# Values of two heads at a time, tokens on the partitions, in a recurrence on one TensorE

## The chip, the cores and the metric

The kernel runs on one core of a Trainium2 chip, as one launch. The metric is the device time of that launch in microseconds (us). The kernel before takes 1971.8 us, the median of 3 runs.

## The reference, cut to what matters

The program is a two-part transformer: a first block (pooling, stick-breaking attention, cross attention, a feed-forward part), then a gated recurrence (HGRN2), a feed-forward part, a latent attention and another feed-forward part. All of it is float32, with 512 tokens and 1024 features. The change touches the recurrence alone:

```python
q, f, i, g = jnp.split(h @ w_in, 4, axis=-1)           # 8 heads of 128 each
forget = lb + (1.0 - lb) * jax.nn.sigmoid(f)
o = _chunk_gated_recurrence(heads(silu(q)), heads(1 - forget), heads(i), heads(log(forget)))
o = _rmsnorm(o, out_norm) * jax.nn.silu(heads(g))
return o.reshape(B, S, D_MODEL) @ w_out
# the recurrence: S_t = diag(exp(log_f_t)) S_{t-1} + k_t v_t^T ;  o_t = S_t^T q_t
```

`h` is the RMS-normed residual, and `i` holds the values `v`.

## The kernel before

Activations lie with features on the partitions and the 512 tokens along the free dimension. Each float32 product is made of three passes at the faster fp32r type: high weights by high operand, low weights by high operand, high weights by low operand (L229 to L231). A weight unit is a 128x1024 block; 4 slots hold units. SyncE loads a unit, ScalarE (ACT) makes its high part (`high`, L204), GpSimd (POOL) subtracts to get the low part in two halves (L3168, L3169), and TensorE (PE) uses it. A unit is made high only when the unit four places ahead has been used.

A projection of one head (`f`, `q`, `v` or `g`) is one unit: 8 blocks by 3 passes, 24 matmuls with 128x128 weights as the stationary operand and 512 tokens moving. The RMS factor is applied per token afterwards, on VectorE (DVE), by `dve_scaled` (L403).

The eight heads run one after the other, and the order on each engine is written out by hand: `pe_head`, `act_head`, `dve_head`, with own versions for the first and last head. Within a head PE does: `pe_attend` of the head before (L1794, L1797); level 0 of the decayed products (`pe_level`, L1837); the `f` tile of the next head; the transposes of `v` to tokens (`pe_to_tokens`, L423); levels 1 and 2; decayed keys to tokens (L423 again); the sum of squares of the head before (L299); the `q` tile; half of the `g` tile; levels 3 and 4; `pe_states` (L1871); the rest of `g`; half of the next `v` tile; `pe_near` (the last level, L1837); the rest of `v`.

For each level DVE makes distances (L2179, L2180), ACT takes the exponential, DVE multiplies (`dve_factors`, L2189), PE forms the pairs, and DVE keeps a part of them under a mask (L2226; L2210 for the near level). A state is copied by ACT (L2120) and updated twice by DVE (L2313). `pe_attend(i)` waits for the next `q`, the values, the second state update and the kept near level. `v` takes this way: PE tile, scaling on DVE (`dve_v`), four 128x128 transposes on PE, a copy on ACT (`act_value_tokens`, L2066).

Of the kernel before, what the change touches and what calls it, by code (L numbers as in the profile page):

```python
# [7 lines left out]
P = 128  # L8
# [1867 lines left out]
def pe_head(m, t, i):
# [12 lines left out]
    def g_tile(quarters):  # L1889
        if i:  # L1890
            t.wait_ge(*m.V.at("hgrn", "g", i - 1))
        pe_tile(m, t, ("hgrn", "g", i), m.gb(3), m.nh, m.nl, quarters)

    def v_tile(quarters):
        t.wait_ge(*m.A.at("hgrn", "vtok", i))
        pe_tile(m, t, ("hgrn", "v", i + 1), m.gb(2), m.nh, m.nl, quarters)

    if i == 0:
        pe_first_head(m, t, g_tile, f_tile, q_tile, v_tile)
        return  # L1900
# [6 lines left out]
    t.wait_ge(*m.V.at("hgrn", "v", i))  # L1907
    pe_to_tokens(m, t, ("hgrn", "vtok", i), m.gb(2), x.vt, TB)
# [7 lines left out]
    q_tile(range(4))  # L1916
    g_tile((0, 1))
    pe_level(m, t, i, 3)
    pe_level(m, t, i, 4)
    pe_states(m, t, i)  # L1920
    g_tile((2, 3))
    v_tile((0, 1))
    pe_near(m, t, i)
    v_tile((2, 3))


def pe_first_head(m, t, g_tile, f_tile, q_tile, v_tile):

    g_tile(range(4))
    f_tile()  # L1930
    q_tile((0,))
    pe_level(m, t, 0, 0)
    t.wait_ge(*m.V.at("hgrn", "v", 0))
    pe_to_tokens(m, t, ("hgrn", "vtok", 0), m.gb(2), Head(m).vt, TB)
    pe_level(m, t, 0, 1)
    q_tile((1,))
    pe_level(m, t, 0, 2)
    q_tile((2, 3))
    pe_decayed_keys(m, t, 0)
# [28 lines left out]
def pe_project_step(m, t, kb):  # L1968

    t.wait_ge(*m.V.at("hgrn", "low_out", kb))  # L1970
    if kb == 0:
        t.wait_ge(*m.A.at("hgrn", "o", KD - 2))
        t.wait_ge(*m.A.at("hgrn", "vtok", KD - 1))
    pe_wide(m, t, kb, [("ffn1", "projected", j) for j in range(WIDE)], m.bigr[:, 0:8 * TILE], m.bigr[:, 8 * TILE:16 * TILE])


def pe_recurrence(m, t):
    pe_norm_start(m, t, "hgrn", [("hgrn", "f", 0), ("hgrn", "q", 0), ("hgrn", "v", 0)])
# [84 lines left out]
def act_value_tokens(m, s, i):  # L2063

    s.wait_ge(*m.T.at("hgrn", "vtok", i))
    s.op.activation(Head(m, i).vtok, m.gb(2), ACT.Copy).then_inc(*m.A.mark("hgrn", "vtok", i))  # L2066


def act_head(m, s, i):
    x = Head(m, i)  # L2070
    last = i == KD - 1
    u = unit_of(m, "hgrn", "g", i) - (2 if 0 < i < KD - 1 else 0)

    if last:
        high_to(m, s, u + WIDE)
    if i:
        act_attend(m, s, i - 1)
        s.wait_ge(*m.V.at("hgrn", "state", i - 1, 2))
    s.tables(LOGEXP)
    s.wait_ge(*m.V.at("hgrn", "cum", i))  # L2080
    s.op.activation(x.eg[:, P:], x.cum[:, P:], ACT.Exp).then_inc(*m.A.mark("hgrn", "eg", i))
    if last:
        act_value_tokens(m, s, i)
    act_decays(m, s, i, 2)
    high_to(m, s, u + (2 if i else 3))
# [5 lines left out]
    if not last:  # L2091
        act_value_tokens(m, s, i)
    if i == 0:
        act_first_head_end(m, s, u)
        return
    if last:
        act_last_head_end(m, s, u)
        return
    act_sigmoid(m, s, i + 1)
    high_to(m, s, u + 3)  # L2100
    act_decays(m, s, i, 4)
    act_head_rstd(m, s, i - 1)
    act_log(m, s, i + 1)
    high_to(m, s, u + 4)
    act_decayed_keys(m, s, i)
    act_silu(m, s, "q", i + 1, Head(m, i + 1).qs)
    act_silu(m, s, "g", i - 1, x.sg)
    s.tables(LOGEXP)
    act_near(m, s, i)
    act_high_out(m, s, i - 1)  # L2110
    act_first_state(m, s, i)
    act_decays(m, s, i + 1, 0)
    high_to(m, s, u + 5)
# [9 lines left out]
def act_first_head_end(m, s, u):  # L2123

    act_sigmoid(m, s, 1)
    act_decays(m, s, 0, 4)
    act_near(m, s, 0)
    act_decayed_keys(m, s, 0)
    act_log(m, s, 1)
    act_silu(m, s, "q", 1, Head(m, 1).qs)  # L2130
    act_first_state(m, s, 0)
    high_to(m, s, u + 4)
    s.tables(LOGEXP)
    act_decays(m, s, 1, 0)
    high_to(m, s, u + 5)
    act_decays(m, s, 1, 1)
# [15 lines left out]
def act_recurrence(m, s):  # L2152
# [4 lines left out]
    high_to(m, s, unit_of(m, "hgrn", "g", 0) + 3)  # L2157
# [108 lines left out]
def dve_v(m, v, i):  # L2266
    v.wait_ge(*m.U.at("hgrn", "v", i))
    if i:
        v.wait_ge(*m.T.at("hgrn", "vtok", i - 1))
    dve_scaled(m, v, Head(m).vt, m.gb(2)).then_inc(*m.V.mark("hgrn", "v", i))  # L2270


def dve_g(m, v, i):
# [3 lines left out]
    dve_scaled(m, v, Head(m).sg, m.gb(3)).then_inc(*m.V.mark("hgrn", "g", i))  # L2277
# [47 lines left out]
def dve_head(m, v, i):  # L2325
# [4 lines left out]
    if i:  # L2330
        dve_v(m, v, i)
# [53 lines left out]

def dve_first_head_end(m, v):
# [22 lines left out]
    dve_g(m, v, 0)  # L2409
# [28 lines left out]
def dve_recurrence(m, v):  # L2438
# [3 lines left out]
    dve_v(m, v, 0)  # L2442
# [766 lines left out]
def weight_units(w):  # L3209
# [37 lines left out]
    q, f, v, g = ([tile(hgrn, part * D + h * P) for h in range(KD)] for part in range(4))  # L3247
# [145 lines left out]
```

## Time and profile before

| | |
|---|---|
| median of 3 runs | 1971.8 us (1971.5 to 1971.82) |
| the profiled execution | 1971.57 us, of which the instructions span 1969.8 us |
| granted TensorE clock, mean | 0.999 |
| PE busy | 1957.3 us, 99% of the span |
| DVE, ACT, POOL busy | 964.6, 942.6, 856.2 us |
| the recurrence | about 780 to 1025 us of the span |

Matmuls overlap, so a busy PE is not a PE at its peak: the distance between the starts of two matmuls tells what one costs. PEld is the load of the stationary operand, which overlaps with PE.

### The profile page before, as it was taken

The numbers are of one execution on the slowest core, as the hardware profiler recorded it, in microseconds if no ns is written. First come the engines' busy times: TensorE is split into PE (matmuls) and PEld (weight loads), VectorE is DVE, ScalarE is ACT, GpSimd is POOL, SyncE is SP. The second block draws the span as 40 slices with busy tenths as digits, with TensorE's granted clock in tenths as the row PEclk, the third lists the DMA queues.
The fourth block names the chain that finished last, engine by engine and source line by source line (L and its number), as shares of the span: only waits on it lengthen the run. The fifth ranks groups of instructions, "written<-read, shape, count | busy, mean of one in ns | idle before, by whom it ended". The sixth has DMA issues, their size and how long they took to land.

```text
span 1969.8 us, 25450 instructions
## 1 busy us (share of the span) xinstructions
PE 1957.3 (99%) x10343; PEld 1598.2 (81%) x10343; DVE 964.6 (49%) x1472; ACT 942.6 (48%) x1361; POOL 856.2 (43%) x668
## 2 busy tenths in 40 slices
PE   9999999999999999999999999999999999999999
PEld 7788888878888887778888888888877788888887
DVE  6645553254301324898874652254269646522551
ACT  6666663343223233777664543244368645422441
POOL 2344334535544553445335544444432255444443
PEclk9999999999999999999999999999999999999999
DMA  7132223323333332222223333332211223333331
GB/s 264 54 96 75 75 76 97 93 72 103 96 104 91 101 101 75 59 82 76 76 65 97 107 97 106 90 98 92 80 52 30 87 86 112 98 102 95 98 97 64
DMA packets 51812, 178.17 MB, mean 90 GB/s; under 512 B 5744, under 2 KB 8944, under 8 KB 51568
## 3 DMA queue, kind: packets, MB, share of 16 engines
q1 hardware_dynamic: 51696, 176.54, 29.6%
q8 instruction: 82, 1.34, 0.3%
q14 instruction: 34, 0.28, 0.0%
HBM read 174.42 MB, written 2.10 MB: 90 GB/s over the span
## 4 chain that ended last, share of the span: by engine, by line
PE 94%; DVE 4%; ACT 1%; POOL 0%; DMA 0%; issue 0%; SPq 0%; DVEq 0%; ACTq 0%; POOLq 0%
PE ps_gemm L229 25%; PE ps_gemm L231 24%; PE ps_gemm L230 24%; PE ps_attend L229 4%; PE ps_attend L231 4%; PE ps_attend L230 4%; PE ps_attend L1837 1%; PE ps_attend L2935 1%; PE ps_attend L946 0%; PE ps_attend L931 0%; PE ps_attend L2860 0%; PE ps_attend L2913 0%; PE ps_attend L934 0%; DVE residual L1348 0%; PE ps_attend L286 0%; DVE scratch L1345 0%
## 5 line engine op out<-in xcount | busy, mean ns | idle before, releaser
L3168 POOL TENSOR_TENSOR weights_low<-weights_raw,weights_high 128x512 fp32r<-128x512 f32 (+1 forms) x330 | 424.2, 1285 | 1068.5 <-ACT weights_high L204 1068.2
L229 PE MATMUL ps_gemm<-normed_high,weights_high 128*128 128x512 f32 x1665 | 655.6, 394 | 3.4 <-DVE normed_low L1370 2.7
L231 PE MATMUL ps_gemm<-normed_low,weights_high 128*128 128x512 f32 x1665 | 647.2, 389 | 0.0
L230 PE MATMUL ps_gemm<-normed_high,weights_low 128*128 128x512 f32 x1665 | 647.0, 389 | 0.0
L204 ACT ACTIVATE weights_high<-weights_raw 128x1024 fp32r<-128x1024 f32 (+1 forms) x339 | 338.5, 1006 | 442.8 <-PE ps_attend L231 215.3
L3169 POOL TENSOR_TENSOR weights_low<-weights_raw,weights_high 128x512 fp32r<-128x512 f32 (+1 forms) x330 | 442.4, 1341 | 0.0
L229 PEld LDWEIGHTS ps_gemm<-normed_high,weights_high 128*128 128x128 f32 x1665 | 313.3, 188 | 73.2 <-DVE normed_low L1370 4.3
L231 PEld LDWEIGHTS ps_gemm<-normed_low,weights_high 128*128 128x128 f32 x1665 | 313.4, 188 | 65.2
L230 PEld LDWEIGHTS ps_gemm<-normed_high,weights_low 128*128 128x128 f32 x1665 | 313.5, 188 | 63.8 <-issue 1.9
L229 PE MATMUL ps_gemm<-operands_high_low,weights_high 128*128 128x512 f32 (+1 forms) x552 | 216.0, 391 | 1.3 <-DVE scratch L2763 1.0
L231 PE MATMUL ps_gemm<-operands_high_low,weights_high 128*128 128x512 f32 (+1 forms) x552 | 214.2, 388 | 0.0
L230 PE MATMUL ps_gemm<-operands_high_low,weights_low 128*128 128x512 f32 (+1 forms) x552 | 214.1, 388 | 0.0
L403 DVE TENSOR_TENSOR scratch<-ps_gemm,rstd 128x512 f32<-128x512 f32 x89 | 60.8, 688 | 227.2 <-PE ps_gemm L231 202.4
L403 DVE TENSOR_TENSOR squares<-ps_gemm,rstd 128x512 f32<-128x512 f32 x106 | 73.1, 690 | 159.4 <-PE ps_gemm L231 128.6
L1540 ACT ACTIVATE ps_attend<-squares,parameters 128x512 f32<-128x512 f32 x88 | 68.9, 783 | 170.1 <-DVE squares L403 170.1
L229 PE MATMUL ps_attend<-operands_high_low,weights_high 128*128 128x512 f32 (+1 forms) x336 | 127.5, 380 | 0.6 <-DVE operands_high_low L322 0.4
L231 PE MATMUL ps_attend<-operands_high_low,weights_high 128*128 128x512 f32 (+1 forms) x336 | 126.4, 376 | 0.0
L230 PE MATMUL ps_attend<-operands_high_low,weights_low 128*128 128x512 f32 (+1 forms) x336 | 126.4, 376 | 0.0
L229 PEld LDWEIGHTS ps_gemm<-operands_high_low,weights_high 128*128 128x128 f32 x552 | 103.7, 188 | 23.5 <-DVE scratch L2763 1.4
L231 PEld LDWEIGHTS ps_gemm<-operands_high_low,weights_high 128*128 128x128 f32 x552 | 103.7, 188 | 21.4
L230 PEld LDWEIGHTS ps_gemm<-operands_high_low,weights_low 128*128 128x128 f32 x552 | 103.7, 188 | 21.0 <-issue 0.2
L1600 DVE SCALAR_TENSOR_TENSOR ps_attend<-squares,parameters,ps_attend 128x511 f32<-128x511 f32 x88 | 66.4, 755 | 76.0 <-ACT ps_attend L1540 76.0
(388 smaller groups left out, 2112.0 us busy)
## 6 DMA issues: line engine op xcount, KB each, us to landing
weights_raw<-weights_full SPq DMA_DIRECT2D x317, 512.0 KB, 3.6
weights_raw<-weights_short SPq DMA_DIRECT2D x24, 128.0 KB, 2.0
residual<-x_tiles SPq DMA_DIRECT2D x4, 512.0 KB, 7.1
out_tiles<-residual SPq DMA_DIRECT2D x8, 256.0 KB, 2.1
parameters<-params SPq DMA_DIRECT2D x1, 1495.5 KB, 9.1
scratch<-memory_tiles SPq DMA_DIRECT2D x2, 256.0 KB, 4.8
scratch<-memory_tiles SPq DMA_DIRECT2D x1, 512.0 KB, 6.1
scratch<-positions SPq DMA_DIRECT2D x1, 256.0 KB, 8.5
```

The lines of the kernel that those rows point to most:

```text
L204: s.op.activation(m.wh[:, j * UNIT:j * UNIT + w], m.raw[:, j * UNIT:j * UNIT + w], ACT.Copy).then_inc(m.s_hi, 1)
L229: t.op.matmul(out, m.wh[:, c:c + P], xh, start=start and n == 0, stop=False, skip_group_check=True)
L230: t.op.matmul(out, m.wl[:, c:c + P], xh, start=False, stop=False, skip_group_check=True)
L231: ins = t.op.matmul(out, m.wh[:, c:c + P], xl, start=False, stop=stop and n == len(pairs) - 1, skip_group_check=True)
L403: return v.op.tensor_tensor(dst, ps, m.rstd[:, 0:dst.shape[1]], ALU.mult)
L1540: s.op.activation(y, m.sq_tile(half), ACT.Identity, bias=m.col(f"conv_b{n - 1}", c), scale=m.col(f"conv_w{n - 1}", 88 + c)).then_inc(*m.A. ...
L1600: v.op.scalar_tensor_tensor(out=y[:, 1:S], in0=u[:, 0:S - 1], scalar=w(1), in1=y[:, 1:S], op0=ALU.mult, op1=ALU.add).then_inc(*m.V.mark(st ...
L1837: ins = t.op.matmul(m.ab(bank)[r:r + n, cols], left[:, rows], right[:, cols], start=c == 0, stop=c == S - P, skip_group_check=True)
L2935: ins = t.op.matmul(m.ab(3, w, kb * P), x.values[4 * (h // 4) + kb][:, h % 4 * P:(h % 4 + 1) * P], x.pt[:, ZOFF[kb]:ZOFF[kb] + w], start=k ...
L3168: g.op.tensor_tensor(m.wl[:, a], m.raw[:, a], m.wh[:, a].bitcast(F32), ALU.subtract)
L3169: g.op.tensor_tensor(m.wl[:, b], m.raw[:, b], m.wh[:, b].bitcast(F32), ALU.subtract).then_inc(m.s_lo, 1)
```

## The change

The weights of the values of heads 2p and 2p+1 lie in two new units, one for each half of the 1024 input features, each with 4 blocks of 128x256. Values are now made as blocks: 128 tokens of the normed residual are the stationary operand, and 256 columns of weights (two heads) move. A block is 8 by 3 = 24 matmuls, and four blocks make the values of two heads with tokens on the partitions. The four transposes of each head, `dve_v` and the copy of 512 columns are gone. The RMS factor of a token is now one number per partition: `pe_norm_columns` turns it with four matmuls of one column, and ACT applies it as it copies a block (16 copies of 128x256 in place of 8 of 128x512).

Even and odd heads get different orders on all three engines. An odd head has blocks 0 and 1 of the next pair, an even head blocks 2 and 3 of its own. The first head has all four blocks of its pair, and its `g` tile moves into the start of the stage, where `v` was. Of the first head's functions the diff below shows what is new and what stays, not what is taken out.

```diff
+def pe_values_block(m, t, p, c, ahead, parts=(0, 1)):
+    out = values_bank(m, p, c)[:, c % 2 * 2 * P:(c % 2 + 1) * 2 * P]
...
+    for part in parts:
+        base = take_unit(m, t, ahead + part)
+        for kb in range(4 * part, 4 * part + 4):
+            hi, lo = (x[:, kb * TILE + c * P:kb * TILE + (c + 1) * P] for x in (m.nh, m.nl))
+            w = slice(base + kb % 4 * 2 * P, base + (kb % 4 + 1) * 2 * P)
+            t.op.matmul(out, hi, m.wh[:, w], start=kb == 0 and (c % 2 == 0 or p == 0 and c == TB - 1), stop=False, skip_group_check=True)
+            t.op.matmul(out, lo, m.wh[:, w], start=False, stop=False, skip_group_check=True)
+            ins = t.op.matmul(out, hi, m.wl[:, w], start=False, stop=kb == KD - 1, skip_group_check=True)
...
+def pe_norm_columns(m, t):
+    t.wait_ge(*m.A.at("hgrn", "rstd"))
+    for c in range(TB):
+        ins = t.op.matmul(m.ab(1)[:, c:c + 1], m.rstd[:, c * P:(c + 1) * P], m.col("ident", 0, 1), start=c == 0,
+                          stop=c == TB - 1, skip_group_check=True)
...
 def pe_head(m, t, i):
...
-    t.wait_ge(*m.V.at("hgrn", "v", i))
-    pe_to_tokens(m, t, ("hgrn", "vtok", i), m.gb(2), x.vt, TB)
...
+    if i % 2:
+        q_tile(range(4))
+        g_tile((0, 1))
+        pe_level(m, t, i, 3)
+        pe_level(m, t, i, 4)
+        pe_states(m, t, i)
+        g_tile((2, 3))
+        pe_values_block(m, t, (i + 1) // 2, 0, 1)
+        pe_near(m, t, i)
+        pe_values_block(m, t, (i + 1) // 2, 1, 1)
+    else:
+        pe_values_block(m, t, i // 2, 2, 0)
+        pe_values_block(m, t, i // 2, 3, 0)
+        q_tile((0, 1))
+        pe_level(m, t, i, 3)
+        pe_level(m, t, i, 4)
+        pe_states(m, t, i)
+        q_tile((2, 3))
+        pe_near(m, t, i)
+        g_tile(range(4))
...
+def pe_first_head(m, t, f_tile, q_tile):
     f_tile()
+    pe_norm_columns(m, t)
+    q_tile((0, 1))
+    pe_values_block(m, t, 0, 0, 1)
+    q_tile((2,))
     pe_level(m, t, 0, 0)
     pe_level(m, t, 0, 1)
+    q_tile((3,))
+    pe_values_block(m, t, 0, 1, 0, (0,))
     pe_level(m, t, 0, 2)
+    pe_values_block(m, t, 0, 1, 0, (1,))
     pe_decayed_keys(m, t, 0)
+    pe_values_block(m, t, 0, 2, 0)
     pe_level(m, t, 0, 3)
+    pe_values_block(m, t, 0, 3, 0, (0,))
+    pe_level(m, t, 0, 4)
+    pe_values_block(m, t, 0, 3, 0, (1,))
     pe_states(m, t, 0)
     pe_near(m, t, 0)
...
+def act_first_head_end(m, s):
...
     act_silu(m, s, "q", 1, Head(m, 1).qs)
+    act_values_block(m, s, 0, 3)
     act_first_state(m, s, 0)
-    high_to(m, s, u + 4)
+    high_to(m, s, unit_of(m, "hgrn", "f", 2))
...
+def dve_even_head_end(m, v, i):
...
+    dve_state(m, v, i, 1)
+    dve_state(m, v, i, 2)
+    dve_q(m, v, i + 1)
+    dve_level_there(m, v, i, LAST)
+    dve_distances(m, v, i + 1, 0)
+    dve_keep_near(m, v, i)
+    dve_distances(m, v, i + 1, 1)
+    dve_g(m, v, i)
...
-    full += [f[0], q[0], v[0], g[0], f[1], q[1], v[1]]
+    full += [f[0], q[0], g[0], f[1], q[1], pair(0, 0), pair(0, 1)]
     for h in range(1, KD - 1):
-        full += [f[h + 1], q[h + 1], g[h], v[h + 1]]
+        full += [f[h + 1]] + ([] if h % 2 else [pair(h // 2, 0), pair(h // 2, 1)]) + [q[h + 1], g[h]]
```

In an odd head ACT makes three units high in one run (`f` of head i+2, then the two halves of the next pair), in an even head `g` and `f` apart from each other; `q` of head i+2 follows at the end of both. In an even head the exponentials and factors of the near level come earlier in ACT's and DVE's order.

## Rows read from the trace of the kernel before

**Rows 1.** The page: span, and busy time of each engine.

```profile
span 1969.8 us, 25450 instructions
PE 1957.3 (99%) x10343; PEld 1598.2 (81%) x10343; DVE 964.6 (49%) x1472; ACT 942.6 (48%) x1361; POOL 856.2 (43%) x668
```

**Rows 2.** Head 3 as a window: length, PE, PEld, DVE, ACT, POOL busy.

```profile
889.30:917.72 28.42, 28.42 (x287) 23.34 (x286) 24.99 (x44) 19.75 (x32) 12.34 (x9) 1.00 0.26 75
```

**Rows 3.** Waits of PE in the recurrence: total us, times, longest us.

```profile
PE ps_attend L1837 <- DVE scratch L2204: 0.6, 1, 0.6
PE ps_attend L423 <- DVE scratch L2305: 0.3, 1, 0.3
PE ps_attend L1837 <- DVE scratch L2189: 0.2, 1, 0.2
```

**Rows 4.** Timeline of PE, head 2: start us, busy us, instruction.

```profile
866.82 0.39 PE L231 MATMUL ps_gemm<-normed_low,weights_high 128*128 128x512 f32 x1
...
867.58 0.41 PE L1837 MATMUL ps_attend<-parameters 128*32 128x32 f32 x13
...
877.05 0.39 PE L231 MATMUL ps_gemm<-normed_low,weights_high 128*128 128x512 f32 x1
877.37 0.42 PE L1837 MATMUL ps_attend<-squares 128*32 128x32 f32 x27
```

**Rows 5.** Timeline of PE, 24 products of 512 columns, then 20 of 256.

```profile
807.71 0.39 PE L229 MATMUL ps_attend<-normed_high,weights_high 128*128 128x512 f32 x1
...
813.14 0.39 PE L229 MATMUL ps_gemm<-normed_high,weights_high 128*128 128x512 f32 x1
...
18.00 0.28 PE L230 MATMUL ps_attend<-operands_high_low,weights_low 128*128 128x256 f32 x1
...
20.41 0.40 PE L229 MATMUL ps_gemm<-normed_high,weights_high 128*128 128x512 f32 x1
```

**Rows 6.** Timeline of PE, head 0 into head 1.

```profile
815.47 0.66 PE L423 MATMUL ps_gemm<-parameters,scratch 128*128 128x128 f32 x4
816.06 0.45 PE L1837 MATMUL ps_attend<-squares 128*32 128x32 f32 x16
...
827.70 0.46 PE L1837 MATMUL ps_attend<-squares 128*32 128x32 f32 x32
...
829.59 1.05 PE L1794 MATMUL ps_gemm<-scratch 128*128 128x128 f32 x8
830.48 0.83 PE L1797 MATMUL ps_gemm<-scratch 128*128 128x128 f32 x6
831.07 0.48 PE L229 MATMUL ps_gemm<-normed_high,weights_high 128*128 128x512 f32 x1
```

**Rows 7.** Timeline of ACT, end of head 0.

```profile
825.83 0.28 ACT L2120 ACTIVATE scratch<-ps_attend 128x128 f32<-128x128 f32 x1 [0.42 <-PE ps_attend L1871]
826.01 1.05 ACT L204 ACTIVATE weights_high<-weights_raw 128x1024 fp32r<-128x1024 f32 x1
```

**Rows 8.** Timeline of POOL, second halves of two units.

```profile
828.52 1.29 POOL L3169 TENSOR_TENSOR weights_low<-weights_raw,weights_high 128x512 fp32r<-128x512 f32 x1
...
888.16 1.27 POOL L3169 TENSOR_TENSOR weights_low<-weights_raw,weights_high 128x512 fp32r<-128x512 f32 x1
```

**Rows 9.** Timeline of DVE, end of head 0, then head 2 into head 3.

```profile
827.86 0.72 DVE L2313 SCALAR_TENSOR_TENSOR scratch<-scratch,ps_attend 128x128 f32<-128x128 f32 x2
...
828.56 0.74 DVE L2210 COPY_PREDICATED scratch<-parameters,ps_attend 128x512 f32<-128x512 uint32 x1
...
886.37 0.69 DVE L2189 TENSOR_TENSOR squares<-squares,scratch 128x512 f32<-128x512 f32 x1
887.85 0.69 DVE L403 TENSOR_TENSOR scratch<-ps_gemm,rstd 128x512 f32<-128x512 f32 x1 [0.79 <-PE ps_gemm L231]
888.46 1.52 DVE L2189 TENSOR_TENSOR squares<-squares,scratch 128x512 f32<-128x512 f32 x1
```

**Rows 10.** Timeline of PE, level 0 of head 3.

```profile
889.30 0.64 PE L1837 MATMUL ps_attend<-squares 128*32 128x64 f32 x16
```

More of the change, by code:

```diff
@@ new lines, in pe_values_block @@
+def pe_values_block(m, t, p, c, ahead, parts=(0, 1)):
+    out = values_bank(m, p, c)[:, c % 2 * 2 * P:(c % 2 + 1) * 2 * P]
+    if p == 0 and c == 2:
+        t.wait_ge(*m.V.at("hgrn", "g", 0))
+    elif c > 1:
+        t.wait_ge(*m.A.at("hgrn", "values", p, 1))
+    elif p == 0:
+        t.wait_ge(*m.V.at("hgrn", "residual", WIDE))
+    else:
+        t.wait_ge(*m.A.at("hgrn", "values", p - 1, 3))
+    for part in parts:
[6 more added lines that the diff above has]
+            ins = t.op.matmul(out, hi, m.wl[:, w], start=False, stop=kb == KD - 1, skip_group_check=True)
+        if c == TB - 1:
+            ins.then_inc(*m.U.mark("hgrn", "v", 2 * p + part))
+        elif part:
+            ins.then_inc(*m.T.mark("hgrn", "values", p, c))
+    if c == TB - 1 and 1 in parts:
+        t.unit += 2
@@ L2060, in act_decayed_keys, with act_norm_columns, act_values_block @@
     s.op.activation(Head(m, i).kbt, m.ab(2, 3 * P), ACT.Copy).then_inc(*m.A.mark("hgrn", "decayed_keys", i))
-def act_value_tokens(m, s, i):
-    s.wait_ge(*m.T.at("hgrn", "vtok", i))
-    s.op.activation(Head(m, i).vtok, m.gb(2), ACT.Copy).then_inc(*m.A.mark("hgrn", "vtok", i))
+def act_norm_columns(m, s):
+    s.wait_ge(*m.T.at("hgrn", "norm_columns"))
+    s.op.activation(m.small[:, 40:44], m.ab(1, TB), ACT.Copy).then_inc(*m.A.mark("hgrn", "norm_columns"))
+def act_values_block(m, s, p, c):
+    by_head = lambda ap: ap.rearrange("p (h d) -> p h d", h=2)
+    if p:
+        s.wait_ge(*m.T.at("hgrn", "out", 2 * p - 1))
+    if c < 2:
+        s.wait_ge(*m.T.at("hgrn", "values", p, 1))
+    elif p == 0 and c == 2:
+        s.wait_ge(*m.T.at("hgrn", "values", 0, 2))
+    else:
+        s.wait_ge(*m.U.at("hgrn", "v", 2 * p + 1))
+    s.wait_ge(*m.A.at("hgrn", "norm_columns"))
+    s.op.activation(by_head(Head(m).values)[:, :, c * P:(c + 1) * P],
+                    by_head(values_bank(m, p, c)[:, c % 2 * 2 * P:(c % 2 + 1) * 2 * P]), ACT.Identity,
+                    scale=m.small[:, 40 + c:41 + c]).then_inc(*m.A.mark("hgrn", "values", p, c))
 def act_head(m, s, i):
     x = Head(m, i)
-    last = i == KD - 1
-    u = unit_of(m, "hgrn", "g", i) - (2 if 0 < i < KD - 1 else 0)
+    last, odd = i == KD - 1, i % 2
+    unit = lambda name, h: unit_of(m, "hgrn", name, h)
     if last:
-        high_to(m, s, u + WIDE)
+        high_to(m, s, unit("g", i) + WIDE)
     if i:
@@ L2078, in act_head @@
         s.wait_ge(*m.V.at("hgrn", "state", i - 1, 2))
+    if i and not odd:
+        act_values_block(m, s, i // 2, 0)
+        act_values_block(m, s, i // 2, 1)
     s.tables(LOGEXP)
@@ L2081, in act_head @@
     s.op.activation(x.eg[:, P:], x.cum[:, P:], ACT.Exp).then_inc(*m.A.mark("hgrn", "eg", i))
-    if last:
-        act_value_tokens(m, s, i)
     act_decays(m, s, i, 2)
-    high_to(m, s, u + (2 if i else 3))
+    if odd and not last:
+        high_to(m, s, unit("g", i))
     for c in range(TB - 1):
@@ L3246, in weight_units @@
     hgrn = w["hgrn_w_in_2"][0]
-    q, f, v, g = ([tile(hgrn, part * D + h * P) for h in range(KD)] for part in range(4))
-    full += [f[0], q[0], v[0], g[0], f[1], q[1], v[1]]
+    q, f, g = ([tile(hgrn, part * D + h * P) for h in range(KD)] for part in (0, 1, 3))
+    pair = lambda p, part: tile(hgrn[part * D // 2:(part + 1) * D // 2], 2 * D + 2 * p * P, 2 * P)
+    full += [f[0], q[0], g[0], f[1], q[1], pair(0, 0), pair(0, 1)]
     for h in range(1, KD - 1):
-        full += [f[h + 1], q[h + 1], g[h], v[h + 1]]
+        full += [f[h + 1]] + ([] if h % 2 else [pair(h // 2, 0), pair(h // 2, 1)]) + [q[h + 1], g[h]]
     full.append(g[KD - 1])
```

129 lines of the change are left out of this document (69 added, 60 removed).

## The prediction, as put on record before the change was run

> **What bounds the kernel now.** I read the page first: PE is busy for 99% of the span, and DVE, ACT and POOL for about half [rows 1]. So time is gained where PE has less to do, or waits less. Next the recurrence head by head: head 3 is one window of 28.42 us, heads 2 to 6 are alike, PE fills all of it, and DVE is busy for 24.99 us [rows 2]. The reader should see two things in that window: PE sets the pace, and DVE has only 3.4 us of slack, some of it in fixed places. Third, the waits of PE: in the whole recurrence three that count here, 0.6 (near level of head 1), 0.3 (decayed keys of head 1) and 0.2 us (level 0 of head 0), 1.1 us together [rows 3]; from head 2 on there are none. Last the timeline of PE, for what one instruction costs, and of DVE, ACT and POOL, for what is ready when. The busy time of a matmul is not its price: 512 columns show 0.39 us, but 24 of them start within 813.14 - 807.71 = 5.43 us, 0.226 each [rows 5].
>
> **A, the transposes.** In head 2 the last product before the transposes starts at 866.82 and level 1 at 867.58, 0.76 us; where levels follow products directly it is 877.37 - 877.05 = 0.32 [rows 4]. The difference, 0.44 us, leaves PE in heads 1 to 7. In head 0 the transposes stand between levels 0 and 1 and take 816.06 - 815.47 = 0.59 [rows 6]. Sum: 7 x 0.44 + 0.59 = 3.7 us less.
>
> **B, the blocks.** PE gets 16 blocks of 24 matmuls with 256 columns for 8 tiles of 24 with 512: the same columns, but twice as many loads of the stationary operand. Products of 256 columns exist at the start of the program: 20 within 20.41 - 18.00 = 2.41 us, 0.1205 each [rows 5], a little more than half of 0.226. A block: 24 x 0.1205 = 2.89 us, half a tile 12 x 0.226 = 2.72, so 16 x 0.17 = 2.8 us more. Lower bound 0 (exactly half). I take 2.8; nothing in those rows differs but which operand is stationary. The Trainium skill (TensorE: Matmul & The Clock Gate, Back-to-back issue gap) gives columns / 2.4 + 2.5 ns between two matmuls at full clock. An estimate from that page: 109 ns for 256 and 216 for 512, so 16 x (24 x 0.1092 - 12 x 0.2158) = 0.5 us in place of 2.8. The rows are dearer than the page at both sizes, and the measurement decides.
>
> **C, the RMS columns.** Four float32 matmuls with 128x128 weights and one column. The trace has none of that shape. The nearest are the four transposes, 0.59 us with the change of kind [rows 6], and the four matmuls of 128 columns in the attention of head 0, 830.48 - 829.59 = 0.89 [rows 6]. Bounds 0.5 and 0.9; I take 0.7.
>
> **What leaves or joins other engines costs nothing by itself.** DVE loses a scaling of 0.69 us per head [rows 9] and a wait for the `v` tile before it. ACT gives 8 copies of 512 columns for 16 of 256, perhaps 2 us more in all: it is busy for 19.75 of 28.42 us [rows 2], and each copy waits behind work that PE finished before. If that cover were gone, 0.4 us per copy would show. The units are as many and as large as before, so the loads move the same bytes.
>
> **D, old waits.** The three waits of 1.1 us [rows 3] go: PE comes 0.5 us later to level 0 of head 0 (C less A), and head 1 is delayed by the next part.
>
> **E, head 0 into head 1: a new wait.** Before, a quarter of `v` lies between the near level and the attention: near starts at 827.70, attention at 829.59 [rows 6]. After, the states, near and attention follow each other with nothing between. With near starting at N, the states end at about N. ACT copies the first state (0.28 [rows 7]), DVE updates twice (0.72 [rows 9]), and only behind that in DVE's order stands the near mask (0.74 [rows 9]); with some 0.1 us of hand-over, attention can start at N + 1.85. PE has finished near at N + 0.4. The wait is 1.45 us. Behind it the first unit of head 1 is late too. Its high part stands behind the state copy on ACT, as before, but the state now comes later: high part N + 1.35 (1.05 us [rows 7]), then two halves on POOL of 1.3 to 1.4 us [rows 8], N + 4.15. PE wants it after the attention, 831.07 - 829.59 = 1.48 us later [rows 6], at N + 3.3. Another 0.85 us. Together 2.3 us. Bounds: 0.9 (only the near mask waited for, the unit in time) and 3.
>
> **F, even head into odd head: a race.** In an even head the `g` tile is the last work before the attention, and DVE scales it (`dve_g`) before the factors of the next head's level 0. In the place of `dve_g` the trace has the `v` scaling: 887.85, next instruction at 888.46, level 0 at 889.30 [rows 9, 10]. A factor takes 0.69 us alone, but 1.52 where it starts under a POOL half [rows 9], and POOL is in one from 888.16 to 889.43 [rows 8]. So level 0's factors end at 889.15 or at 889.98, while PE wants them at about 889.15 (0.44 less by A, two blocks more by B). The price lies between 0 and 0.85 for each of heads 3, 5 and 7; I take half, 3 x 0.43 = 1.3 us. The Trainium skill (SBUF — State Buffer, Who interferes with whom) says that DVE and GpSimd share a pair of ports under an exclusive lock. The two factor rows fit that: same instruction, 0.69 and 1.52 us.
>
> **Sum.** -3.7 + 2.8 + 0.7 - 1.1 + 2.3 + 1.3 = +2.3 us on the profiled execution's own 1971.57 us, 1973.9. That run lies 0.23 us under the median of the runs, so the forecast for the median is 1974.1 us, and the rivals below are set against the median too.
>
> **Rivals.**
> *The work saved shows.* F costs nothing, E its lower bound, the rest as above: -3.7 + 2.8 + 0.7 - 1.1 + 0.9 = -0.4, 1971.4 us. For it: DVE loses an instruction in each head, and POOL may be done earlier. Against: E is a chain of durations that all stand in rows. Chance 0.25.
> *Cheap blocks, faster.* 256 columns cost exactly half of 512, and E and F nothing: -3.7 + 0 + 0.5 - 1.1 = -4.3, 1967.5 us. It decides only if all three come true together in one way: the load of the stationary operand hidden as well as behind 512 columns. By the page's formula named under B it would be 0.5 us dearer. Against: 20 products in a row at 0.1205. Chance 0.06.
> *Odd heads starve, slower.* Three units in a row go through POOL in an odd head (f, then both halves of a pair). Each unit takes two halves, at least 2.6 us [rows 8], DVE's factors and products stretch by 0.83 us when they meet one [rows 9], and the second half of the pair is wanted in the block just before the near level. If unit or near factors come 1.5 us late in heads 1, 3 and 5, that is 4.5 us more, 1978.6 us. It decides from about 0.5 us a head, since the forecast is 1.6 us from the bound above. For it: DVE's 3.4 us of slack. Against: the near level comes at the end of the head, and 0.69 us of scaling are gone. Chance 0.19.
> The forecast itself has chance 0.5, with a range of its own of 1971.8 to 1976.
>
> **How the numbers follow.** A change of 0.2%, 3.9 us, is about what a measurement of this kernel tells from none: 1967.9 to 1975.7. Faster than that only in the second rival: 0.06. Slower: the third rival, and a small part of the forecast's upper end: 0.2. The same: 0.74. With all bounds added the sum runs from -3.7 + 0 + 0.5 - 1.1 + 0.9 = -3.4 to -3.7 + 2.8 + 0.9 + 3 + 2.6 = +5.6 with the old waits kept. The range is 1969.5 to 1977.5: it leaves out the second rival and the far half of the third.
>
> **What will show it.** A: no L423 into ps_gemm; levels 1 and 2 begin 0.32 us after a product's start. B: 24 matmuls of a block in 2.7 to 2.9 us. C: a group of one-column matmuls, 0.5 to 0.9 us. E: a wait of PE at L1794 of some 1.5 us for DVE at the near mask, and one at the first product of head 1 for POOL. F: waits of PE at level 0 of heads 3, 5, 7 for DVE's factors. The prediction is wrong if heads 2 to 6 in pairs are shorter or longer than 56.8 us by more than 1 us, or if head 0 into head 1 shows no wait.

## The result, and the profile after

The changed kernel takes 1977.71 us, the median of 7 runs (1977.58 to 1979.3); the kernel before, run beside it, 1971.8 us (1971.5 to 1973.15). The ratio is 1.0029, 95% interval 1.002 to 1.0039: slower by 5.9 us. The forecast was 1974.1, with a range that ended at 1977.5. The profiled execution took 1977.71 us, with a span of 1975.8. Runs of one kernel can differ by some 2 us, the longer ones at a mean granted TensorE clock of 0.998 or 0.999 and most of the shorter ones at 1.000, and one run of e10, of 2413 us at 0.759, is left out below.

The page of the changed kernel, which answers to [rows 1]:

```profile
span 1975.8 us, 25766 instructions
PE 1956.8 (99%) x10511; PEld 1605.1 (81%) x10511; DVE 964.5 (49%) x1458; ACT 944.8 (48%) x1370; POOL 858.6 (43%) x668
```

PE is busy for as long as before, in a span that is 6.0 us longer: the time went into waits. The recurrence in four windows tells where: from its first product to the first product of head 1, to level 0 of head 2, to level 0 of head 7, and to the sum of squares behind the last product. Columns: stretch, length, busy time of PE, PEld, DVE, ACT, POOL, granted clock, DMA share, GB/s. First the kernel before:

```profile
781.33:831.07 49.74, 48.36 (x371) 37.94 (x371) 43.52 (x73) 36.10 (x58) 19.53 (x14) 1.00 0.18 50
831.07:860.89 29.82, 28.84 (x288) 23.15 (x286) 28.98 (x48) 21.15 (x35) 14.47 (x10) 1.00 0.28 87
860.89:1002.88 141.99, 141.99 (x1426) 116.70 (x1425) 125.19 (x216) 100.77 (x162) 63.88 (x41) 1.00 0.25 75
1002.88:1025.32 22.44, 22.44 (x259) 18.28 (x259) 17.71 (x32) 14.15 (x25) 9.00 (x7) 1.00 0.32 95
```

The changed kernel:

```profile
781.48:833.86 52.38, 49.27 (x422) 41.42 (x423) 44.02 (x70) 36.98 (x60) 19.52 (x14) 1.00 0.15 46
833.86:865.41 31.55, 28.93 (x305) 24.25 (x306) 29.66 (x47) 22.21 (x35) 18.35 (x12) 1.00 0.34 102
865.41:1007.86 142.45, 141.56 (x1526) 120.71 (x1526) 122.88 (x205) 101.19 (x168) 61.80 (x39) 1.00 0.24 72
1007.86:1031.15 23.29, 22.05 (x255) 17.88 (x255) 18.56 (x32) 14.00 (x25) 9.88 (x7) 1.00 0.28 91
```

The lengths differ by +2.64, +1.73, +0.46 and +0.85, in all 5.7 us. Head 1 is the odd one: PE has no more to do in it, and DVE is busy for 29.66 of 31.55 us, the least slack of the four. The waits of PE in the changed recurrence, against [rows 3] (total us, times, longest us):

```profile
PE ps_gemm L1803 <- DVE scratch L2297: 1.5, 1, 1.5
PE ps_attend L1846 <- DVE parameters L2276: 1.5, 2, 1.2
PE ps_attend L1846 <- DVE squares L2276: 1.5, 3, 0.9
PE ps_gemm L1958 <- POOL weights_low L3277: 0.8, 1, 0.8
...
PE ps_attend L423 <- DVE scratch L2385: 0.5, 1, 0.5
PE ps_attend L1846 <- DVE scratch L2291: 0.5, 1, 0.5
PE ps_gemm L229 <- POOL weights_low L3277: 0.4, 1, 0.4
```

The timeline of PE places them. Here head 0 into head 1 (against [rows 6]) and then levels and decayed keys of head 1, the second half of the pair's unit, its near level, and head 7's level 2; in brackets the wait and who ended it:

```profile
829.64 0.46 PE L1846 MATMUL ps_attend<-squares 128*32 128x32 f32 x32
831.63 1.13 PE L1803 MATMUL ps_gemm<-scratch 128*128 128x128 f32 x8 [1.53 <-DVE scratch L2297]
...
833.86 0.47 PE L229 MATMUL ps_gemm<-normed_high,weights_high 128*128 128x512 f32 x1 [0.43 <-POOL weights_low L3277]
...
841.62 0.46 PE L1846 MATMUL ps_attend<-squares 128*32 128x32 f32 x32 [0.88 <-DVE squares L2276]
842.56 0.55 PE L423 MATMUL ps_attend<-parameters,scratch 128*128 128x128 f32 x3 [0.48 <-DVE scratch L2385]
...
858.27 0.35 PE L1958 MATMUL ps_gemm<-weights_high,normed_high 128*128 128x256 f32 x1 [0.80 <-POOL weights_low L3277]
...
860.39 0.46 PE L1846 MATMUL ps_attend<-squares,scratch 128*32 128x32 f32 x32 [0.45 <-DVE scratch L2291]
...
1015.80 0.46 PE L1846 MATMUL ps_attend<-parameters 128*32 128x32 f32 x32 [1.24 <-DVE parameters L2276]
```

The first two waits were forecast. The five in heads 1 and 7 were not (two of them stood in head 1 before, and D took them for gone). What stands before them is seen in the timelines of DVE and then of POOL at the start of head 1:

```profile
831.37 1.22 DVE L2266 TENSOR_TENSOR parameters<-scratch 128x256 f32<-128x256 f32 x1
832.52 1.49 DVE L2267 TENSOR_TENSOR parameters<-scratch 128x256 f32<-128x256 f32 x1
833.92 0.41 DVE L2266 TENSOR_TENSOR scratch<-scratch 128x256 f32<-128x256 f32 x1
...
836.17 1.36 DVE L2276 TENSOR_TENSOR scratch<-scratch 128x512 f32<-128x512 f32 x1 [0.78 <-ACT scratch L2073]
837.45 1.51 DVE L2266 TENSOR_TENSOR squares<-scratch 128x256 f32<-128x256 f32 x1
```

```profile
831.04 1.27 POOL L3276 TENSOR_TENSOR weights_low<-weights_raw,weights_high 128x512 fp32r<-128x512 f32 x1 [20.18 <-ACT weights_high L204]
832.27 1.45 POOL L3277 TENSOR_TENSOR weights_low<-weights_raw,weights_high 128x512 fp32r<-128x512 f32 x1
835.70 1.28 POOL L3276 TENSOR_TENSOR weights_low<-weights_raw,weights_high 128x512 fp32r<-128x512 f32 x1 [1.98 <-ACT weights_high L204]
836.93 1.75 POOL L3277 TENSOR_TENSOR weights_low<-weights_raw,weights_high 128x512 fp32r<-128x512 f32 x1
```

POOL stood idle for 20.18 us. Then its unit (`f` of head 2) came just before DVE began the distances of head 1, which take 0.41 us alone and 1.22 and 1.49 here; the next unit (`q`) falls on a factor and a distance. Four of these five DVE rows are stretched, by 3.6 us together.

The rest came as forecast. Between the RMS columns and the next tile there are 0.81 us, a block of 24 matmuls takes 814.41 - 811.53 = 2.88 us, and the transposes are gone. The timeline of PE:

```profile
807.86 0.95 PE L1973 MATMUL ps_attend<-parameters,rstd 128*128 128x1 f32 x8
808.67 0.49 PE L229 MATMUL ps_gemm<-normed_high,weights_high 128*128 128x512 f32 x1
...
811.53 0.28 PE L1958 MATMUL ps_gemm<-weights_high,normed_high 128*128 128x256 f32 x1
...
814.41 0.40 PE L229 MATMUL ps_gemm<-normed_high,weights_high 128*128 128x512 f32 x1
```

### The profile page after: what moved, and what is told of

Same layout as the page of the kernel before. It is cut to its first block, busy times and chain, and to the rows that moved or that the text cites. A ratio compares the mean times of both kernels' runs of the same rounds, so it can differ in the third digit from the quotient of the medians.

```text
span 1975.8 us, 25766 instructions
## 1 busy us (share of the span) xinstructions
PE 1956.8 (99%) x10511; PEld 1605.1 (81%) x10511; DVE 964.5 (49%) x1458; ACT 944.8 (48%) x1370; POOL 858.6 (43%) x668
## 4 chain that ended last, share of the span: by engine, by line
PE 93%; DVE 4%; ACT 1%; POOL 0%; issue 0%; DMA 0%; SPq 0%; DVEq 0%; ACTq 0%; POOLq 0%
PE ps_gemm L229 24%; PE ps_gemm L231 24%; PE ps_gemm L230 24%; PE ps_attend L229 4%; PE ps_attend L231 4%; PE ps_attend L230 4%; PE ps_attend L1846 1%; PE ps_gemm L1958 1%; PE ps_attend L3043 1%; PE ps_gemm L1960 1%; PE ps_gemm L1959 1%; PE ps_attend L946 0%; PE ps_attend L931 0%; PE ps_attend L2968 0%; ACT weights_high L204 0%; PE ps_attend L3021 0%
## 5 line engine op out<-in xcount | busy, mean ns | idle before, releaser
L229 PE MATMUL ps_gemm<-normed_high,weights_high 128*128 128x512 f32 (+1 forms) x1601 | 629.0, 393 | 4.9 <-DVE normed_low L1370 3.9
L231 PE MATMUL ps_gemm<-normed_low,weights_high 128*128 128x512 f32 (+1 forms) x1601 | 621.5, 388 | 0.0
L230 PE MATMUL ps_gemm<-normed_high,weights_low 128*128 128x512 f32 (+1 forms) x1601 | 621.3, 388 | 0.0
L229 PEld LDWEIGHTS ps_gemm<-normed_high,weights_high 128*128 128x128 f32 x1601 | 300.6, 188 | 72.2 <-DVE normed_low L1370 5.5
L231 PEld LDWEIGHTS ps_gemm<-normed_low,weights_high 128*128 128x128 f32 x1601 | 300.6, 188 | 62.7
L230 PEld LDWEIGHTS ps_gemm<-normed_high,weights_low 128*128 128x128 f32 x1601 | 300.7, 188 | 61.3 <-issue 1.7
L403 DVE TENSOR_TENSOR scratch<-ps_gemm,rstd 128x512 f32<-128x512 f32 x81 | 55.4, 689 | 228.3 <-PE ps_gemm L231 203.8
```

The costliest lines, as they stand in the source:

```text
L229: t.op.matmul(out, m.wh[:, c:c + P], xh, start=start and n == 0, stop=False, skip_group_check=True)
L230: t.op.matmul(out, m.wl[:, c:c + P], xh, start=False, stop=False, skip_group_check=True)
L231: ins = t.op.matmul(out, m.wh[:, c:c + P], xl, start=False, stop=stop and n == len(pairs) - 1, skip_group_check=True)
L403: return v.op.tensor_tensor(dst, ps, m.rstd[:, 0:dst.shape[1]], ALU.mult)
```

## The experiments

Lengths of the four windows in the profiled execution, taken at the same points in each kernel, the time of that execution, and the median of the kernel's runs (the kernel before ran beside each group of them at 1971.7 to 1972.2 us):

| kernel | head 0 | head 1 | heads 2 to 6 | head 7 | profiled | median |
|---|---|---|---|---|---|---|
| before | 49.74 | 29.82 | 141.99 | 22.44 | 1971.6 | 1971.8 |
| changed | 52.38 | 31.55 | 142.45 | 23.29 | 1977.7 | 1977.7 |
| e1 unit early | 51.75 | 30.33 | 142.41 | 23.31 | 1975.8 | 1976.1 |
| e3 g behind | 52.37 | 31.54 | 141.40 | 22.31 | 1975.6 | 1976.2 |
| e4 decays first | 51.71 | 30.52 | 142.45 | 23.27 | 1976.1 | 1977.7 |
| e8 three units early | 54.07 | 28.46 | 141.35 | 22.34 | 1974.1 | 1974.3 |
| e10 two units | 54.71 | 29.69 | 142.00 | 22.32 | 1976.6 | 1975.9 |
| e12 lows cut | 51.74 | 28.47 | 142.49 | 23.30 | 1974.0 | 1974.0 |
| e13 lows cut, g behind | 51.74 | 28.47 | 142.59 | 22.34 | 1973.2 | 1972.3 |
| b1 before, unit late | 50.09 | 30.63 | 141.99 | 22.41 | 1972.9 | 1975.4 |
| b2 before, lows cut | 49.79 | 28.59 | 141.95 | 22.36 | 1970.6 | 1970.6 |

**Theory.** Two orders cost the time. POOL's low halves fall on DVE's work in head 1, because the first head's end moved and its units are made in other places than DVE can bear; and the scaling of `g` at the end of even heads comes ahead of the factors of the next head. **Rivals:** three units in a row in odd heads are too much; or head 1 is late just because the first head ends late; or the blocks cost more than their count.

**e1: one unit made earlier.** In `act_first_head_end`:

```diff
     act_near(m, s, 0)
+    high_to(m, s, unit_of(m, "hgrn", "f", 2))
...
     act_first_state(m, s, 0)
-    high_to(m, s, unit_of(m, "hgrn", "f", 2))
```

> The changed kernel with one ACT instruction moved: the high part of head 2's f unit is made at the beginning of the first head's end (behind the near level's exponentials) and no longer behind the copy of the first state. Theory (the late unit: POOL works on it at 831.0 to 833.7, just under DVE's distances of head 1, and PE waits for it, so head 1 starts late on DVE and stays late): PE's 0.43 us at the first product goes, the distances of head 1 take 0.42 us each, level 2 and the decayed keys of head 1 wait at most 0.3 us, the second half of the pair's unit and the near level no longer wait; 2 to 3 us less than the changed kernel, 1975.0 us. Rival (the three units in a row in an odd head are what delays head 1, the first head's end has little to do with it): only the 0.43 us go, the waits of 0.88, 0.80 and 0.45 us in head 1 stay, 1977.2 us.

Measured 1976.08 us (ratio to before 1.0022, 1.0013 to 1.0031). That is 1.6 us less than the changed kernel. Head 0 became 0.63 us shorter (the wait for the unit) and head 1 1.22, more than the rival allows; but the waits of 0.8 us for the pair's unit and 0.5 at the near level stayed. The theory held for the start of head 1 and missed its end.

**e2: half of the f tile ahead of the attention.** e1, and in `pe_head`:

```diff
-    pe_attend(m, t, i - 1)
     if i == 1:
         f_tile((0, 1))
+    pe_attend(m, t, i - 1)
```

> e1 and one thing more: PE takes the first half of head 2's f tile between the near level and the attention of head 0, so that products fill the 1.5 us in which the attention waits for the near mask. Theory: no wait at the attention, but the updates, the near mask and the distances of head 1 follow the states on DVE as before, so that level 2 of head 1 is what waits now, 1.5 to 2.3 us; 0 to 0.5 us less than e1, 1974.7 us. Rival (PE's wait at the attention is itself the price): the 1.5 us are won in full, 1973.5 us.

Measured 1975.93 us (1.0012 to 1.0029): nothing won over e1. The wait at the attention is gone, and level 2 (1.22 us) and the decayed keys of head 1 (2.62) wait in its place in the profiled execution (1977.95 us), as the theory said and longer. DVE sets the pace there, not PE.

**e3: scaling of g behind the factors.** `dve_g(i)` leaves the end of `dve_even_head_end`, and in `dve_head`:

```diff
     dve_factors(m, v, i, 0)
+    if i > 2 and i % 2:
+        dve_g(m, v, i - 1)
     dve_factors(m, v, i, 1)
```

> The changed kernel with the scaling of g of heads 2, 4 and 6 moved behind the factors of level 0 of heads 3, 5 and 7. Theory (race of the even head's last scaling with level 0, and in head 7 the 0.69 us that it and POOL add to the factors of levels 1 and 2): the waits of 0.31 to 0.35 us at level 0 of heads 3, 5 and 7 go, and level 2 of head 7 waits 0.6 us or less in place of 1.24; 1.0 to 2.0 us less, 1976.2 us. Rival (level 0 is late because DVE is late as a whole in odd heads): the waits come back at level 1 or 2 of heads 3, 5 and 7, the time stays within 0.4 us of 1977.7.

Measured 1976.18 us (1.0012 to 1.0031), 1.5 less than the changed kernel: 1.05 us in heads 2 to 6 and 0.98 in head 7, and nothing in heads 0 and 1. No wait is left at level 0 of heads 3, 5 and 7 or at level 2 of head 7: one move takes both. It is not safe everywhere: in the profiles of e6, e9, e10, e11 and e13, which have the same move, PE waits 0.55 or 0.56 us at the decayed keys of head 3, head 5 or both, where POOL meets DVE's products for them.

**b1: the kernel before with one unit late.** In its `act_first_head_end`:

```diff
     act_first_state(m, s, 0)
+    s.tables(LOGEXP)
     high_to(m, s, u + 4)
-    s.tables(LOGEXP)
```

> The kernel before with only the high part of head 2's f unit moved behind the table load on ACT, some 1.3 us later, at the end of head 0. No block, no new order of heads is in it. Theory (the late unit alone delays head 1 on DVE): POOL works at 828.4 to 831.1, DVE's distances of head 1 stretch to 1.2 to 1.5 us each, and head 1 waits at level 1 or 2 and at the decayed keys for 0.8 to 1.5 us more than before: 1972.6 to 1973.3 us. Rival (blocks or units of pairs are needed for the loss in head 1): the distances may stretch, but PE waits no more than before, 1971.8 us.

The runs lie between 1972.3 and 1977.2 us, median 1975.42, ratio 1.0003 to 1.0021; the profiled one took 1972.91. In it, head 0 is 0.35 us longer and head 1 0.81, with these waits of PE where the kernel before has [rows 3]:

```profile
PE ps_attend L1837 <- DVE scratch L2204: 0.7, 1, 0.7
PE ps_attend L1837 <- DVE squares L2189: 0.5, 1, 0.5
PE ps_attend L423 <- DVE scratch L2305: 0.5, 1, 0.5
```

A unit that comes some 1.3 us late makes head 1 of the old kernel late as well, without any block. The median lies above that profile because of the clock: the granted one was 0.998 or 0.999 wherever the time was 1975.4 us or more, and 1.000 below 1973.5. In which stretch it fell no profile shows.

**e4: both exponentials ahead of the next unit.** e1, and:

```diff
     act_decays(m, s, 1, 0)
+    act_decays(m, s, 1, 1)
     high_to(m, s, unit_of(m, "hgrn", "q", 2))
-    act_decays(m, s, 1, 1)
```

> e1 and one thing more: at the end of the first head ACT makes both exponentials for levels 0 and 1 of head 1 before the high part of the q unit, which stood between them. In e1 the factors of level 1 wait 0.77 us for the second exponential and then run under POOL's half (1.36 us). Theory (DVE is late in head 1 because of the first head's end, and all waits of head 1 hang on that): DVE is 1.5 to 2 us earlier, and with it go not only the waits at level 2 (0.3) and the decayed keys (0.3) but also those 18 us later, 0.80 us for the second half of the pair's unit, whose high part stands on ACT behind a logarithm that waits for DVE, and 0.5 us for the near factors: 1.3 to 1.9 us less than e1, 1974.2 us. Rival (three units in a row are too much for POOL in head 1 whatever DVE does): 0.80 and 0.5 us stay, 0.6 us less than e1, 1975.2 us.

Measured 1977.65 us (1.0017 to 1.0039), in the profiled execution 1976.13: not better than e1 (1976.08 and 1975.78). The waits of 0.80 and 0.5 us at the end of head 1 are gone, as the theory wanted, but level 2 now waits 1.4 us and head 1 is 0.19 longer. DVE was early, so ACT was, so POOL was, and POOL's next two units hit DVE's next work (timeline of DVE in e4):

```profile
834.84 1.52 DVE L2266 TENSOR_TENSOR squares<-scratch 128x256 f32<-128x256 f32 x1
836.28 1.51 DVE L2267 TENSOR_TENSOR squares<-scratch 128x256 f32<-128x256 f32 x1
...
838.10 1.67 DVE L2402 TENSOR_TENSOR operands_high_low<-sum_of_squares,operands_high_low 128x512 fp32r<-128x512 f32 x1
839.69 1.75 DVE L2276 TENSOR_TENSOR squares<-squares,scratch 128x512 f32<-128x512 f32 x1
```

**e5 and e6: the moves together.** e5 is e4 with e3's move. e6 is e5 with the second half of the last block behind the near level on PE, and the copy of the first state ahead of that block's copy on ACT.

> e4 and e3 together. Theory (the two losses lie in different heads and add up): no wait of PE in the recurrence but the 1.5 us at the attention of head 0; 1.6 to 2.1 us less than e4, 1972.3 us. Rival (DVE is full in head 3 and on, so that what is won in head 1 is given back): within 0.5 us of the better of e3 and e4.

> e5 and one thing more: in head 0 the second half of the last block stands behind the states and the near level and no longer ahead of them, and ACT copies the first state before that block's columns. Theory (near to attention is a chain of the mask on DVE behind the updates, and what PE has in between counts): attention waits 0.3 to 0.8 us in place of 1.5; 0.7 to 1.2 us less than e5, 1971.3 us. Rival (the copy of the last block on ACT, or near factors, take the place of the mask): the wait moves to near or stays at 1.2 us or more, within 0.3 us of e5.

Measured 1973.89 (1.0004 to 1.0022) and 1974.26 us (1.0005 to 1.0022). In e5 e3's gain adds up with what is won in head 1, so its rival falls; but its theory missed too, since level 2 of head 1 still waits 1.35 us and the decayed keys 0.48. e6 halves the wait at the attention to 0.8 us and loses that again, at level 2 of head 1 (1.75) and at the decayed keys of head 5 (0.55).

**e7: the same stationary operand twice in a row.** In `pe_values_block` the products `lo` by `wh` and `hi` by `wl` change places.

> The changed kernel with the second and third matmul of each triple in the blocks exchanged, so that the two that share the high half as stationary operand follow each other. It asks what the blocks' 2.8 us are made of. Theory (some 13 ns between any two matmuls, 120.5 ns for 256 columns as 226 for 512, whatever is loaded): 24 matmuls still start within 2.87 us, the time stays within 0.3 us of the changed kernel, 1977.7 us. Rival (the load of another stationary operand is what costs): a third of the loads is spared, up to 8 x 13 ns in each of 16 blocks, 1.7 us less, 1976.0 us.

Measured 1977.71 us (1.0021 to 1.0049), the windows within 0.03 us of the changed kernel's, as the theory has it. But the order spares no load: both profiles count 10511 of them (PEld), and in the blocks of e7 the same block of `normed_high` is loaded twice in a row. So the rival's condition did not come about. A load of the operand that is already there costs as much as a new one; whether the 0.16 us of a block beyond half a tile belong to the loads or to the matmuls stays open.

**e8 and e9: three units into the first head.** e8 is e3 with the high parts of `f` (behind the sigmoid), `q` (behind the near exponentials) and `g` (behind the silu) in `act_first_head_end`. e9 adds the moves of e2 and e6 (with e6's order of copies on ACT).

> e3, and all three units that head 1 opens with (f, q and g) get their high part within the first head, where POOL stands idle for 20 us: f behind the sigmoid, q behind the near exponentials, g behind the silu. In e4 to e6 level 2 of head 1 waited longer the earlier DVE was, since ACT's next high parts came earlier too. Theory (what head 1 loses is DVE under POOL's halves: in e5 distances of level 3, 1.5 us twice, the squares' low part 1.7 and factors of level 2 1.75, some 4 us more than alone): those four take 0.42, 0.42, 0.7 and 0.7 us, PE waits in head 1 for 0.3 us at most, and only the 1.5 us at the attention of head 0 stay; 1.5 to 2 us less than e5, 1972.1 us. Rival (DVE and ACT in head 1 are too long by themselves, POOL is not needed for it): level 2 and the decayed keys still wait 1 us or more, within 0.5 us of e5, 1973.8 us.

> e8 with the two moves on PE together: the second half of the last block behind the near level (e6), and the first half of head 2's f tile ahead of the attention (e2). Theory (with POOL out of DVE's way, PE's wait at the attention can be filled, as it could not in e2): no wait at the attention, none over 0.5 us in head 1, 1.0 to 1.7 us less than e8, 1970.8 us, so 1 us under the kernel before. Rival (the filled wait appears at level 2 of head 1, as in e2): within 0.5 us of e8.

Measured 1974.26 (1.0004 to 1.0023) and 1974.46 us (1.0005 to 1.0023). In head 1 the theory held: the four DVE instructions take 0.42, 0.42, 0.68 and 0.68 us, PE waits nowhere in it, and it shrinks from e4's 30.52 to 28.46 us (both in e8). But POOL now met DVE in head 0, and the gain was lost there, at the near mask and level 4. Neither theory's time came. e9 still waits 1.57 us at level 4, 0.77 at the near level, and twice at decayed keys. The waits of PE in e8:

```profile
PE ps_gemm L1803 <- DVE scratch L2298: 2.3, 1, 2.3
PE ps_attend L1846 <- DVE scratch L2277: 1.6, 1, 1.6
```

**e10 and e11: two units together.** e3 with the high parts of `f` and `q` behind the near exponentials of head 0; e11 adds the moves of e9.

> e3, and two units of head 1 (f and q) get their high part together behind the near exponentials of head 0; that of g stays in head 1. In e8 the f unit behind the sigmoid put POOL on the factors of level 3 and the scalings of head 0 (3.6 us more on DVE), and level 4 and the near mask of head 0 waited for that. Theory (POOL costs nothing where DVE has slack, and that is behind 824 us in head 0): level 4 of head 0 does not wait, the attention waits 1.5 to 1.8 us, level 2 and the decayed keys of head 1 together at most 1 us; 0.5 to 1.5 us less than e5 and e8, 1973.0 us. Rival (any place in head 0 or 1 costs DVE the same, the loss only moves): within 0.5 us of e5 and e8, 1974.0 us.

> e10 with the two moves on PE of e9 (second half of the last block behind the near level, first half of head 2's f tile ahead of the attention). Theory: no wait at the attention of head 0, level 2 and decayed keys of head 1 wait 0.5 to 1.5 us, heads 3 and 5 up to 0.6 us each at the decayed keys as in e9; 0.5 to 1.5 us less than e10, 1972.0 us, which is the kernel before. Rival (as in e2, the wait goes to level 2 in full): within 0.4 us of e10.

e10: 1975.87 us (1.0008 to 1.0027), worse than e5: the two units fell on the near factors and the scan, and the attention waited 2.63 us for the near mask. The theory's claim of slack there was wrong. e11: 1972.92 us (0.9996 to 1.0013), the best of the changed kernels that do all the work, within 0.2% of the kernel before and not ahead of it.

**e12, e13, b2: POOL's work cut, every instruction in its place.** The cut is in `gpsimd_program`, e13 has e3's move with it, and b2 is the kernel before with the cut alone; the low parts of three units are computed only in 8 of each half's 512 columns:

```diff
+        if u in [unit_of(m, "hgrn", *x) for x in (("f", 2), ("q", 2), ("g", 1))]:
+            a, b = (slice(x.start, x.start + 8) for x in (a, b))
```

> The changed kernel with all instructions in their places, but POOL computes only 8 columns of each half of three units, f of head 2, q of head 2 and g of head 1; the rest of their low parts is left as it was in the buffer. Theory (DVE under POOL's halves is what makes head 1 late): the distances, factors and products of head 1 that took 1.2 to 1.75 us take 0.42 to 0.7, the unit is there when PE wants it, and PE waits no more at level 2, the decayed keys, the pair's unit and the near level of head 1; only the 1.5 us at the attention stay: 3 to 4 us less than the changed kernel, 1974.2 us. Rival (head 1 is late because the first head ends late, POOL has little part in it): only the wait for the unit goes, 0.7 us less, 1977.0 us.

> e12 with the move of the scaling of g (e3). Theory (what is left is the sum of the transposes, the blocks, the RMS columns and the wait at the attention, -3.7 + 2.9 + 0.8 + 1.5, without the race and the follow-on in head 1): 1.5 to 2.1 us less than e12, 1972.5 us, within 1 us of the kernel before. Rival (the blocks cost somewhere else too): 1973.5 us or more.

> The kernel before with the same cut: 8 columns of each half of the same three units. Theory (there POOL's halves fall beside DVE's work on the path, except at the decayed keys): 0.3 to 0.8 us less than the kernel before, 1971.2 us. Rival (POOL's halves cost either kernel the same): 2.5 to 3.5 us less, 1968.8 us, and then they explain no difference.

Measured 1973.96 (1.0001 to 1.0018), 1972.27 (0.9992 to 1.0009) and 1970.57 us (0.9982 to 1.0). e12 is 3.75 us under the changed kernel, b2 only 1.24 under the kernel before, more than the 0.3 to 0.8 expected of it and half of what its rival needs. The windows of e12, then of b2, for head 1:

```profile
833.04:861.51 28.47, 28.47 (x309) 24.12 (x307) 25.72 (x44) 21.15 (x34) 13.68 (x12) 1.00 0.34 107
```

```profile
831.33:859.92 28.59, 28.59 (x288) 23.24 (x287) 25.66 (x47) 20.63 (x34) 10.39 (x10) 1.00 0.25 75
```

PE is busy in all of head 1, in both. DVE's busy time falls from 29.66 us (47 instructions in the window) to 25.72 (44), and the window by 3.08. And without these halves head 1 is 0.12 us shorter after the change than before, where terms A (-0.44) and B (two blocks, +0.34) say -0.10. This settles head 1: the halves of the three units cost the kernel before 1.2 us there and the changed one 3.1. The three units that follow one another at the end of head 1 (`f` of head 3 and the pair) are whole in e12, and PE does not wait for them.

## Why the prediction was wrong

The sum's own terms, by window: head 0 +2.9 (A -0.59, B +0.7, C +0.7, D -0.2, E +2.3), head 1 -1.0 (A -0.44, B +0.35, D -0.9), heads 2 to 6 +0.85 (A -2.2, B +1.75, F +1.3), head 7 -0.44 (A). Measured +2.64, +1.73, +0.46 and +0.85. Two windows hold; head 1 is 2.7 us off and head 7 1.3. That is the miss of 3.4 us on the recurrence.

**A, B, C** stand. A block takes 2.87 or 2.88 us ahead of another product and 2.96 to 3.05 ahead of other work, the RMS columns 0.81. An estimate from the formula that the Trainium skill (TensorE: Matmul & The Clock Gate, Back-to-back issue gap) gives for an isolated matmul is 109 ns for 256 columns; 24 in 2.88 us are 120, so that formula stays under the trace. e7 shows that the difference is not the change of the operand.

**E**, as far as it goes, was right: the attention waits 1.53 us for the near mask (1.45 forecast), and the late unit costs 0.63 us in head 0 by e1 (0.85 forecast; the list of waits shows 0.43). **The step that failed** is its sentence on the late unit, "Another 0.85 us", together with D, by which all three old waits go. It priced the late unit as a wait of PE and not as a transfer of POOL's 2.7 us onto DVE's distances and factors of head 1, the head with the least slack. Level 2, decayed keys, the pair's second unit and the near level were late behind that: two of D's three waits stayed, with 0.48 and 0.45 us. With the unit early again (e1) head 1 is 1.22 us shorter, and with the halves of `f`, `q` and `g` gone (e12) 3.08, with no wait of PE left in it. D's third wait did go, though its "C less A" is not 0.5 us but 0.7 less 0.59, 0.1. The price of one such meeting stood in [rows 9] (0.69 and 1.52), and the prediction used it for F alone. The Trainium skill (SBUF — State Buffer, Who interferes with whom) says that a DVE instruction with two inputs in SBUF contends with a GpSimd instruction that reads SBUF, and that issue order decides which of them is blocked. e12 agrees with the first: 1.22 and 1.49 us for the distances become 0.41 and 0.42. The second does not show in the rows of e3 and e13 in the last section.

**F** was right at level 0: heads 3, 5 and 7 wait 0.28 to 0.31 us each, where 0.43 was taken. It stopped there. In head 7 POOL has three units in a row, and the same late scaling pushes the factors of levels 0 and 1 (2.86 us for both) and so level 2, another 1.24. The timeline of DVE in the changed kernel, start of head 7:

```profile
1006.03 0.69 DVE L403 TENSOR_TENSOR scratch<-ps_gemm,rstd 128x512 f32<-128x512 f32 x1 [1.74 <-PE ps_gemm L231]
1006.64 2.86 DVE L2276 TENSOR_TENSOR squares<-squares,scratch 128x512 f32<-128x512 f32 x2
```

e3 gave back both parts, 2.0 us of the windows.

**The rivals.** "Odd heads starve" named the right engine and the wrong heads: pairs of heads take 56.98 and 56.83 us, against about 56.8 before, and the pair's unit was late only in head 1, where DVE was already late. It named POOL's halves on DVE, but hung them on the three units in a row, which e12 leaves whole; that its 1978.6 us lies near the measured time is luck. "The work saved shows" fails on E. In heads 2 to 6, with e3, the change saves 0.6 us (141.99 to 141.40): transposes and blocks nearly cancel.

**Open.** No order tried here frees heads 0 and 1 of POOL altogether, so whether the changed kernel can beat the one before is not settled. e13, which leaves POOL's work on three units out, is as fast as the kernel before with its work left in, but 1.70 us slower than b2, the kernel before with the same work left out. So POOL is not all of it: the wait of 1.53 us at the attention, which E forecast, is still there in e13, and head 0 is 1.95 us longer than in b2.

## What to carry to other kernels

When a transfer or a unit becomes late, ask not only who waits for it but which engine works while it is being made: price every instruction that it will now lie beside. Look for the stretch in which the second engine has the least slack, here under 1 us in 30, and follow it to its end before calling a wait gone. Where an instruction is moved ahead of a chain, its price is paid at every later link that has no slack, not only at the first.

## What the runs showed of the hardware

Where POOL and DVE meet, the stretch can fall on either side. Under a POOL half that began at 840.99 in the changed kernel three DVE instructions kept their 0.55 and 0.68 us, and the half took 2.65; in e4, where a half began at 837.92 and DVE's product after it at 838.10, DVE's took 1.67 and 1.75. The order of the starts does not settle it: in head 3 of e3 and of e13 a half began 0.11 us behind the same factor, ahead of DVE's two products for the decayed keys. In e3 these took 0.55 us each and the half 2.66; in e13 they took 1.65 and 1.64 and the half 1.73, and PE waited 0.56 us. Instructions of DVE that read PSUM, such as the scaling of 0.68 us at 842.43 in the changed kernel, showed no stretch there: the 23 scalings of its recurrence take 0.69 us on average.

Behind two long waits the clock was lower. In e2's profiled execution (1977.95 us, 2.0 over its median) PE waited 1.22 and 2.62 us with 32 small matmuls between, and the granted clock fell to its lower level, 1.2 GHz, and was back at 2.4 GHz within the stretch from 845.5 to 847.5. The windows of that stretch in e2 (columns as above, the clock third from the end):

```profile
841.50:843.50 2.00, 0.53 (x3) 0.54 (x4) 2.00 (x3) 0.00 (x0) 1.00 (x1) 0.77 0.11 8
843.50:845.50 2.00, 2.00 (x7) 1.61 (x6) 1.90 (x6) 1.89 (x4) 0.00 (x0) 0.50 0.80 252
845.50:847.50 2.00, 2.00 (x10) 1.61 (x8) 1.84 (x5) 2.00 (x4) 0.88 (x1) 0.88 0.01 2
```

In e10 the same came behind a wait of 2.63 us, and the attention after it took 2.98 us in place of 1.55 in e8, where the clock stayed at 1.00 behind a wait of 2.3 us. So the wait in e10 cost 1.4 us more than its length.
